# Second-order products of a long convolution given to GpSimd, with weight splits and one gate moved in the order

**Profile.** One profiled execution on the slowest core, in us unless ns is written; L12 is line 12 of the kernel. 1 busy time (PEld: TensorE's weight loads), 2 busy tenths in 40 slices (PEclk: granted clock), 3 DMA queues, 4 the chain that ended last, 5 costly groups with the idle time before them and its releaser, 6 DMA issues.

```text
span 1778.4 us, 21432 instructions
## 1 busy us (share of the span) xinstructions
PE 1748.8 (98%) x7776; PEld 1407.0 (79%) x7776; DVE 1044.0 (59%) x1181; ACT 637.8 (36%) x891; POOL 719.2 (40%) x303
## 2 busy tenths in 40 slices
PE   7999999999999999999999999999999999999999
PEld 6887788887788888888787788887876667787887
DVE  6777466765653365376775466784425653858541
ACT  5222222225544755322222222223445644333321
POOL 2443344434422421444344344444453443444443
PEclk9999999999999999999999999999999999999999
DMA  5332222334211220332333233322521014222243
GB/s 177 105 101 98 83 95 96 109 97 168 83 60 60 87 68 25 101 124 95 122 104 99 80 114 96 105 94 87 183 81 30 32 36 178 83 95 95 95 133 116
DMA packets 45231, 172.88 MB, mean 97 GB/s; under 512 B 5177, under 2 KB 5177, under 8 KB 44380
## 3 DMA queue, kind: packets, MB, share of 16 engines
q1 hardware_dynamic: 39888, 150.75, 26.1%
q10 hardware_dynamic: 5260, 20.94, 3.3%
HBM read 161.05 MB, written 10.62 MB: 97 GB/s over the span
## 4 chain that ended last, share of the span: by engine, by line
issue 62%; PE 18%; POOL 16%; DVE 1%; ACT 1%; POOLq 1%; DMA 0%; SPq 0%; DVEq 0%; ACTq 0%
POOL wlo L258 16%; PE psum L292 5%; PE psum L294 5%; PE psum L293 5%; PE psum L1577 1%; POOLq L266 0%; PE psum L1566 0%; PE psum L1538 0%; DMA xT<-x_dram 0%; ACT whi L280 0%; PE psum L1532 0%; DVE small L1848 0%; POOLq L256 0%; ACT mprob L1727 0%; DVE merged_hi L1272 0%
## 5 line engine op out<-in xcount | busy, mean ns | idle before, releaser
L258 POOL TENSOR_TENSOR wlo<-raw,whi 128x1024 fp32r<-128x1024 f32 (+3 forms) x266 | 677.0, 2546 | 983.1 <-ACT whi L280 983.0
L280 ACT ACTIVATE whi<-raw 128x1024 fp32r<-128x1024 f32 (+3 forms) x267 | 291.9, 1094 | 729.8 <-PE psum L294 723.7
L292 PE MATMUL psum<-h_hi,whi 128*128 128x512 f32 x1360 | 539.0, 396 | 7.0 <-POOL wlo L258 3.8
L294 PE MATMUL psum<-h_hi,wlo 128*128 128x512 f32 x1360 | 530.6, 390 | 0.0
L293 PE MATMUL psum<-h_lo,whi 128*128 128x512 f32 x1360 | 530.3, 390 | 0.0
L292 PEld LDWEIGHTS psum<-h_hi,whi 128*128 128x128 f32 x1360 | 256.0, 188 | 67.1 <-issue 8.7
L293 PEld LDWEIGHTS psum<-h_lo,whi 128*128 128x128 f32 x1360 | 255.9, 188 | 55.0 <-issue 3.1
L294 PEld LDWEIGHTS psum<-h_hi,wlo 128*128 128x128 f32 x1360 | 255.8, 188 | 54.1
L292 PE MATMUL psum<-mid_hi,whi 128*128 128x512 f32 x352 | 138.1, 392 | 0.0
L293 PE MATMUL psum<-mid_lo,whi 128*128 128x512 f32 x352 | 137.0, 389 | 0.0
L294 PE MATMUL psum<-mid_hi,wlo 128*128 128x512 f32 x352 | 137.0, 389 | 0.0
(11 more groups left out here) (339 smaller groups left out, 2448.7 us busy)
## 6 DMA issues: line engine op xcount, KB each, us to landing
raw<-wk_dram SPq DMA_DIRECT2D x220, 512.0 KB, 3.7
raw<-wd_dram SPq DMA_DIRECT2D x32, 704.0 KB, 4.1
raw<-wp_dram SPq DMA_DIRECT2D x8, 640.0 KB, 3.9
spectra_scratch<-spec_out ACTq DMA_DIRECT2D x8, 512.0 KB, 7.3
x_scratch<-xT ACTq DMA_DIRECT2D x2, 2048.0 KB, 7.5
xT<-x_scratch ACTq DMA_DIRECT2D x8, 512.0 KB, 4.7
spec<-spectra_scratch ACTq DMA_DIRECT2D x2, 2048.0 KB, 10.2
raw<-wq_dram SPq DMA_DIRECT2D x8, 320.0 KB, 2.9
```

The costliest lines, as they stand in the source:

```text
L258: pool.tensor_tensor(wlo[s][:, 0:w], raw[s][:, 0:w], whi[s][:, 0:w].bitcast(F32), ALU.subtract).then_inc(lo_ready, 1)
L280: act.activation(whi[s][:, 0:w], raw[s][:, 0:w], ACT.Copy).then_inc(hi_ready, 1)
L292: pe.matmul(dst, s_hi, m_hi, start=start and i == 0, stop=False, **kw)
L294: last = pe.matmul(dst, s_lo, m_hi, start=False, stop=stop and i == n - 1, **kw)
```

**Starting point.**

| | before |
|---|---|
| time, median of 3 runs | 1777.73 us (1777.55 to 1780.19) |
| the profiled execution's own time | 1780.19 us |
| its span in the trace | 1778.4 us |
| busy: TensorE, VectorE, GpSimd, ScalarE | 98%, 59%, 40%, 36% |
| ScalarE split of a unit (L280), mean | 1094 ns |
| GpSimd split of a unit (L258), mean | 2546 ns |
| ScalarE copy of transposed x1 (L2249), mean, 1480 to 1570 us | 594 ns |
| VectorE side taps (L2204, L2207), each, 1500 to 1509 us | 0.75 us |

**Computes.**

```python
u = short_conv(hy_in, w_short[l], b_short[l])
v_h, x1, x2 = jnp.split(u, 3, axis=-1)
zc = v_h
for o, gate in enumerate((x1, x2)):
    zc = gate * long_conv(zc, k_spec[:, o], hy_bias[l, o])
u_hy = (zc * jax.nn.silu(z_hy)) @ w_hy_out[l]
...
def long_conv(u, k_spec, bias):
    L = u.shape[1]
    y = jnp.fft.irfft(jnp.fft.rfft(u, n=2 * L, axis=1) * k_spec[None], n=2 * L, axis=1)[:, :L]
    return y + u * bias
```

**Change tried.** The four upper products of each half move from VectorE to GpSimd, which does them between weight splits: after that of unit u + 2 for half 0, after that of u + 7 for half 1. ScalarE splits unit u + 6 only after it has made `Y_hi` of half 0. In HyenaInputs, TensorE's gate product (unit `fill0`) comes ahead of transpose 5 and not of transpose 6, and ScalarE splits the unit `hy_in` + 10 (which is u + 1 of `long0`) at step 6, ahead of copying transpose 5, and not at step 7.

```diff
--- before.py
+++ after.py
@@ -2180,7 +2180,7 @@
                 for i in range(8):
                     if i + 3 < 8:
                         self.tensor_unit(pe, i + 3)
-                    elif i == 6:
+                    elif i == 5:
                         pe.wait_ge(mla.copied0, 2 * HEADS)
                         merge2.tensor_gate(pe, 0, 6)
                     pe.wait_ge(self.conv, i + 1)
@@ -2241,14 +2241,13 @@
                         if j >= 2:
                             act.wait_ge(self.turned, j - 1)
                         self.middle(act, j, bank(j % 4))
-                        split_hi_to(act, BASE["hy_in"] + min(j + 5, 10))
+                        split_hi_to(act, BASE["hy_in"] + min(j + 5, 11))
                     if j:
                         i = j - 1
                         act.wait_ge(self.turned, i + 1)
                         dst = self.by_token(i, v_hi if i < 4 else x1tok)
                         act.activation(dst, self.turned_bank(i), ACT.Copy).then_inc(self.hi if i < 4 else self.copied, 1)
                     if j == 7:
-                        split_hi_to(act, BASE["hy_in"] + 11)
                         merge2.scalar_gate(act, 0, 6)
 
             def vector(self, dve):
@@ -2402,7 +2401,7 @@
                 hyena_in.scalar_x2(act, 2 * o, self.side_bank(0))
                 split_hi_to(act, base + 4)
                 hyena_in.scalar_z(act, 2 * o, self.side_bank(1))
-                split_hi_to(act, base + 7)
+                split_hi_to(act, base + 6)
                 self.scalar_hi(act, 0)
                 self.scalar_evens(act, 1)
                 merge2.scalar_gate(act, 4 * o + 1, here)
@@ -2429,8 +2428,22 @@
                 for d, (a, b) in zip(dst, ((0, 0), (1, 1), (0, 1), (1, 0))):
                     eng.tensor_tensor(d[:, :], k[a], x[b][:, :], ALU.mult).then_inc(signal, 1)
 
-            def vector_upper(self, dve, j):
-                self.multiply(dve, self.upper_prod, self.spectrum(j)[2:], self.even_sum, self.upper)
+            def pool_upper(self, pool, j):
+                n = 2 * self.o + j
+                pool.wait_ge(self.halves, 4 * n + 4)
+                if n == 0:
+                    pool.wait_ge(filters.loaded, 32)
+                if n:
+                    pool.wait_ge(self.f32, 4 * n)
+                self.multiply(pool, self.upper_prod, self.spectrum(j)[2:], self.even_sum, self.upper)
+
+            def pool(self, pool):
+                u = BASE[f"long{self.o}"]
+                stream_lo(pool, u + 2, u + 3)
+                self.pool_upper(pool, 0)
+                stream_lo(pool, u + 3, u + 8)
+                self.pool_upper(pool, 1)
+                stream_lo(pool, u + 8, u + 13)
 
             def vector(self, dve):
                 o = self.o
@@ -2451,10 +2464,6 @@
                     if j:
                         merge2.vector_part(dve, 2 * o, 4 * o + 2)
                     self.multiply(dve, self.prod, self.spectrum(j)[:2], low, lower)
-                    dve.wait_ge(self.halves, 4 * n + 4)
-                    if n:
-                        dve.wait_ge(self.f32, 4 * n)
-                    self.vector_upper(dve, j)
                     if j == 0:
                         hyena_in.sides(dve, 8 + n, self.side_bank(0))
                         hyena_in.vector_z(dve, n, self.side_bank(1))
@@ -2579,7 +2588,11 @@
             pool.wait_ge(lo_ready, 2)
             stream_lo(pool, 2, BASE["mla_z"])
             mla.pool(pool)
-            stream_lo(pool, BASE["hy_in"] + 4, UNITS)
+            stream_lo(pool, BASE["hy_in"] + 4, BASE["long0"] + 2)
+            long0.pool(pool)
+            stream_lo(pool, BASE["fill1"], BASE["long1"] + 2)
+            long1.pool(pool)
+            stream_lo(pool, BASE["merge2"], UNITS)
 
         @block.scalar
         def _(act):
```

**Predicted.** TensorE, 98% busy, was taken to bound the kernel; -3.9 us saved, +3.0 us for the transpose chain and +3.4 us for late splits gave +2.5 us, 1780.2 us, range 1776.0 to 1785.0 us.

**After the run.** The edit cost 0.92% of the run time.

The changed kernel took 1798.45 us (median of 4 runs, 1793.87 to 1798.61) against 1777.64 us for the kernel before beside it: 1.0092 times, 95% interval 1.0077 to 1.0107. It is slower, by about 16 us by that ratio, where 2.5 us had been forecast. The ratio takes in all 27 executions of the changed kernel on record (1790.7 to 1798.7 us, median 1793.28), and three of the four behind the median above are among the slowest of them. The profiled execution took 1793.13 us, with a span of 1791.3 us.

A forecast was written before the change was run, and what follows sets the result against it.

The forecast's parts named there:

- TensorE as the bound: Whole kernel: TensorE, 98% busy, bounds it; its waits in the two long convolutions, 4.8 us, cap any saving.
- The exposed chain in the short convolution: Before transpose 7: split, copy and taps, no longer hidden by the gate product, take 4.0 us, 3.0 us lost.
- GpSimd's block: After the split of u + 2: four products at half a split's 2.40 us each take 4.8 us.
- The wait behind that block: TensorE waits for u + 3 after z, 1.7 us once in each long convolution, 3.4 us in all.
- The second block of each long convolution: Products after u + 7: no added wait forecast; half of 1.8 us of existing weight-split waits counted as saved.
- The savings at the back transform: Y_lo and the merge part ready before the back transform asks: 1.4 + 1.6 us given back.
- The clock: No term in the forecast; added waits of 3.0 and 3.4 us were counted at their own length.

**Why the prediction was wrong.**

The main cause of the slowdown is that GpSimd, which splits the streamed weights in a fixed order, was given four products in one block of 6.82 us between two splits. The next split came 2.6 to 2.9 us late, four times, TensorE stood idle, and its granted clock fell behind some of these waits. With the same products on GpSimd cut into two pairs with a split between them, the kernel took 1781.05 us, where the change as it is took 1790.7 to 1798.7 us (median of four 1798.45), and no wait behind the products was left. With the products back on VectorE it took 1780.87 us.

Step by step:

- **TensorE as the bound, right.** TensorE's work sets the time, and what the change costs or saves starts as TensorE's waits.
- **The exposed chain in the short convolution, right in size.** With the gate product moved away from ahead of the last transposes, a wait of 3.0 us was forecast; the trace shows one of 2.98 us. With this order put back as well as the products in pairs, the kernel took 1776.28 us; with the pairs alone 1781.05 us, 4.8 us more, so the clock behind the wait, 0.66 from 1510 to 1515 us, cost some 1.8 us on top.
- **GpSimd's block, mis-sized.** Four products were put at 4.8 us, half a split each. They took 6.82 us, 1.71 each. With VectorE held back until they were done, they took 5.03 us: the size rule was nearly right for a quiet VectorE, and the rest came from VectorE working beside them on two SBUF inputs. VectorE's own four products beside them took 6.51 us, against 2.49 us with GpSimd idle in the kernel before. The kernel before showed such a price already, a GpSimd split of 5.12 us beside VectorE's work where 2.40 is usual. The Trainium skill says in "SBUF — State Buffer", section "Who interferes with whom", that a VectorE tensor_tensor with both inputs in SBUF contends with GpSimd's reads, and that the port pair which the two share is an exclusive lock. The trace agrees roughly: taking turns would give 1.26 + 0.62 = 1.88 us for a product of each engine (an estimate from the times without the other), and each product took 1.6 to 1.7 us on either engine.
- **The wait behind that block, mis-sized.** In the kernel before, 4.0 us lie between GpSimd's split for the side input z of half 0 and the last moment to begin the next split, that for the second forward transform (an estimate: z is done 6.4 us after the first split, and the next takes 2.4). A block of 4.8 us overruns this by 0.9 us; the forecast said 1.7 us, and no row gives the other 0.8. The blocks of 5.03 and 6.82 us made TensorE wait 1.05 and 2.8 us, which is what each is over 4.0.
- **The second block of each long convolution, with the wrong sign.** The prediction counted a late split only ahead of the second forward transform, and took the waits on splits elsewhere, two of 0.97 and 0.86 us ahead of the side input z of half 1, as half saved, 0.9 us. Just ahead of this unit GpSimd does its second block, and the unit came 2.9 and 2.6 us late. In the kernel before GpSimd is idle for 5.20 us there, room for a block of 4.8 us but not for one of 6.82. And in the changed kernel, where TensorE no longer waits in the back transform ahead of it, only 4.3 and 4.6 us lay between the split before the block and the last moment to begin the next one (an estimate from the rows, with 2.4 us for the split).
- **The savings at the back transform, mis-sized.** The prediction took back all of the 3.0 us of waits for Y_lo and the merge part, because ScalarE makes Y_hi ahead of the weight split for the back transform of half 0. It put nothing for that split coming later. In the changed kernel no wait is left there, but TensorE comes later by then. With both causes of the loss taken away, TensorE waits 1.66 us there in each long convolution, until 0.1 us after GpSimd's late split: 3.3 of the former 4.8 us of all waits. So these products with this order save 1.5 us, not 3.9.
- **The clock, left out.** Waits were priced at their own length. With the five new waits filled with 55 matmuls of no use the granted clock stayed at 1.00 there, and the kernel took 1787.81 us: 10 us for the waits. Unfilled it took 1790.7 to 1798.7 us: 3 to 11 us more for the clock. In the profiled execution, 1793.13 us, the stretches under 1.00 add up to about 5.2 us lost (an estimate: the missing share of each stretch of 5 us), and it was 5.4 us slower than the profiled one with the waits filled. The granted clock of 0.50 is the lower of the two levels, 1.2 GHz. The Trainium skill has it in "TensorE: Matmul & The Clock Gate", part 1, that an idle TensorE is throttled to half its clock and that activity releases it; the trace agrees, with 12 matmuls in 5 us at 0.50 and 24 at 1.00.

Put right, the sum is +9.3 us of waits (14.1 for 4.8), near the 10 us measured with the clock held up, and 3 to 11 us of clock.

What stays open: why the clock falls behind some waits of 2.6 to 3.0 us and not behind others of the same length, and what the kernel would take with the products in pairs and every split in its old place.

**What to carry to other kernels.**

An engine that serves a stream in fixed order has no idle time to give but the longest piece that fits between two of its deadlines, however low its busy share: compare the block that you add, at its price beside a busy VectorE, with the gap left at that place, and cut it to fit. Whoever moves a product in front of a chain must ask what had hidden that chain, and whoever lets a split wait must ask who needs it next. And where TensorE is the bound, do not price a new wait of some microseconds at its own length, since the clock can fall behind it: here a wait of 2.98 us cost 4.8 us, and 9.3 us of waits cost about 16 us.

**What the runs showed of the hardware.**

Matmuls without use, put into the idle gaps, made a kernel faster: 1787.2 to 1789.8 us with 55 of them, 1790.7 to 1798.7 without, though the data came no earlier. And one product of 128x512 on GpSimd took 1.71 us beside VectorE's products and 1.26 us with VectorE held back, while VectorE's own products went from 0.62 us with GpSimd idle to 1.63 us each.
